# Gated DeltaNet and short convolution trunk: oldest conv tap first, carried columns copied after the silu, squares on ScalarE, new engine order

**Profile.** One profiled execution on the slowest core, in us unless ns is written; L12 is line 12 of the kernel. 1 busy time (PEld: TensorE's weight loads), 2 busy tenths in 40 slices (PEclk: granted clock), 3 DMA queues, 4 the chain that ended last, 5 costly groups with the idle time before them and its releaser, 6 DMA issues.

```text
span 1689.1 us, 43338 instructions; the slowest of 8 cores (1673.4 to 1689.1 us)
## 1 busy us (share of the span) xinstructions
PE 1515.5 (90%) x13372; PEld 844.3 (50%) x13372; DVE 1049.0 (62%) x1657; ACT 1011.1 (60%) x2354; POOL 945.8 (56%) x1697
## 2 busy tenths in 40 slices
PE   2668899899999898898997699999999999999997
PEld 2335556555555555565555434444444444444443
DVE  2657888888888887888887535553433343444221
ACT  4758999999999998999999724341111111111211
POOL 5657877778777877778777422223433333332233
PEclk9889999999999999999999978889999999999999
DMA  8433100100000102100006063354433131311242
GB/s 198 93 51 52 27 2 2 28 2 3 3 2 3 27 3 33 21 3 2 3 9 93 4 162 106 120 140 84 76 51 50 26 50 26 51 25 26 89 156 105
DMA packets 33533, 84.74 MB, mean 50 GB/s; under 512 B 3872, under 2 KB 4128, under 8 KB 33312
## 3 DMA queue, kind: packets, MB, share of 16 engines
q0 software_dynamic: 20496, 37.82, 15.0%
q1 hardware_dynamic: 12816, 44.15, 8.3%
HBM read 103.00 MB, written 16.78 MB: 71 GB/s over the span
## 4 chain that ended last, share of the span: by engine, by line
PE 72%; issue 9%; DVE 7%; ACT 5%; POOL 5%; DMA 2%; POOLq 1%; DVEq 0%; SPq 0%; ACTq 0%
PE psum L219 69%; DVE cacc L994 2%; PE psum L220 2%; DVE Mb L995 2%; DMA wn<-pre_norm_w 1%; DVE U L994 1%; ACT ex L652 1%; ACT X L652 1%; ACT L652 1%; DMA AQ<-x 1%; POOL kd L1443 1%; ACT rowsT L652 0%; ACT bv L652 0%; ACT yT L652 0%; ACT oj L652 0%
## 5 line engine op out<-in xcount | busy, mean ns | idle before, releaser
L994 DVE SCALAR_TENSOR_TENSOR cacc<-psum,gcw,cacc 128x512 f32<-128x512 f32 x384 | 282.8, 746 | 11.3 <-ACT cacc L652 1.4
L219 PE MATMUL psum<-yT,scwa 128*128 128x512 bf16 x1024 | 226.8, 384 | 1.5 <-ACT yT L961 1.5
L219 PE MATMUL psum<-yT,gw 128*128 128x512 bf16 x1024 | 222.3, 379 | 0.0
L652 ACT ACTIVATE scrB<-psum 128x512 f32<-128x512 f32 x64 | 38.2, 597 | 290.8 <-PE psum L219 290.7
L219 PE MATMUL psum<-hT,yT 128*128 128x512 bf16 x768 | 203.2, 406 | 4.2 <-POOLq L170 2.6
L994 DVE SCALAR_TENSOR_TENSOR U<-psum,E_l,U 128x512 bf16<-128x512 f32 x192 | 143.6, 748 | 63.2 <-PE psum L219 59.4
L219 PEld LDWEIGHTS psum<-yT,scwa 128*128 128x128 bf16 x1024 | 100.9, 99 | 125.4 <-issue 15.5
L995 DVE TENSOR_TENSOR sc_cu<-psum,scrA 128x512 f32<-128x512 f32 x64 | 44.2, 691 | 191.6 <-PE psum L219 188.6
L219 PEld LDWEIGHTS psum<-yT,gw 128*128 128x128 bf16 x1024 | 100.2, 98 | 120.8
L995 DVE TENSOR_TENSOR Mb<-psum,mask 128x512 bf16<-128x512 f32 x192 | 131.7, 686 | 46.2 <-PE psum L219 46.1
L994 DVE SCALAR_TENSOR_TENSOR sc_t<-sc_cu,sc_cw,sc_t 128x512 f32<-128x512 f32 x128 | 96.2, 751 | 72.6 <-POOL sc_t L1660 65.9
(11 more groups left out here) (167 smaller groups left out, 3571.6 us busy)
## 6 DMA issues: line engine op xcount, KB each, us to landing
xs<-x SPq DMA_DIRECT2D x16, 512.0 KB, 4.7
scwa<-w_sc POOLq DMA_DIRECT2D x32, 256.0 KB, 7.4
mid<-xs SPq DMA_DIRECT2D x16, 512.0 KB, 5.5
xs<-mid SPq DMA_DIRECT2D x16, 512.0 KB, 3.4
gw<-w_sc POOLq DMA_DIRECT2D x32, 256.0 KB, 7.0
out<-xs SPq DMA_DIRECT2D x16, 512.0 KB, 2.6
AQ<-x SPq DMA_DIRECT2D x8, 512.0 KB, 5.8
yT<-x SPq DMA_DIRECT2D x8, 512.0 KB, 6.0
```

The source lines that it names most:

```text
L219: mm = lambda out, l, r, start=True, stop=True: e.matmul(out, lhsT=l, rhs=r, start=start, stop=stop)
L652: act = lambda out, i, f, **kw: e.activation(out=out, in_=i, func=f, **kw)
L994: stt = lambda o, a, s, b, op0, op1: e.scalar_tensor_tensor(out=o, in0=a, scalar=s, in1=b, op0=op0, op1=op1)
```

**Old kernel.**

| | before |
|---|---|
| time, median of 3 | 1683.17 us (1682.32 to 1687.19) |
| profiled execution | 1690.99 us, span of its slowest core 1689.1 us |
| spans of the 8 cores | 1673.4 to 1689.1 us |
| TensorE busy | 1515.5 us, 90% |
| VectorE busy | 1049.0 us, 62% |
| ScalarE busy | 1011.1 us, 60% |
| GpSimd busy | 945.8 us, 56% |
| the chain that ended last | PE 72%, issue 9%, DVE 7%, ACT 5%, POOL 5% |

**Task.**

```python
def causal_depthwise_conv(x, w):
    width = w.shape[0]
    t = x.shape[1]
    xp = jnp.pad(x, ((0, 0), (width - 1, 0), (0, 0)))
    return sum(w[j] * xp[:, j:j + t] for j in range(width))

def gated_deltanet_mixer(h, w_in, conv_w, a_log, dt_bias, norm_w, w_out):
    proj = h @ w_in
    qkv, z, b_logit, a_logit = jnp.split(proj, [...], axis=-1)
    qkv = jax.nn.silu(causal_depthwise_conv(qkv, conv_w))
    q, k, v = jnp.split(qkv, [GDN_QK, 2 * GDN_QK], axis=-1)
    q, k = l2_normalize(q), l2_normalize(k)      # sum of squares over 128 channels of a head
    beta = jax.nn.sigmoid(b_logit)
    g = -jnp.exp(a_log) * jax.nn.softplus(a_logit + dt_bias)
    o = chunked_gated_delta_rule(q, k, v, g, beta)   # triangular solve per chunk, scan over chunks
    return (rms_norm(o, norm_w) * jax.nn.silu(z)) @ w_out

for i in range(2):
    h = rms_norm(x, pre_norm_w[i])
    x = x + rms_norm(mixer_i(h), post_norm_w[i])
```

**Patch.** The first tap is now the oldest one: ScalarE's `tap0` writes columns 3 to 514 of `cacc`, overwriting them, and VectorE adds taps 3, 2 and 1 onto it. The first three columns hold what the block before left over; GpSimd's `keep` copies them there after the silu of the tile that used the buffer before, in one copy of two pieces where both a save and a restore are due, and `carried` with its addition and its clearing is gone. The silu waits for the last tap alone. The first of the two GpSimd passes over the squares of q and k becomes a ScalarE activation (`qk_square`, 4 a window); the second, which splits off the low part, stays. The orders of all four engines' loops are rearranged, and the loop's beginning is moved, so that some work stands in the turn before; only pieces of that are shown.

```diff
@@ -83,8 +83,8 @@
         wz = gb_("wz", [128, 8, 512], BF16)
         kq = [gb_(f"kq{i}", [128, 4, 512], BF16) for i in range(3)]
         vt = [gb_(f"vt{i}", [128, 4, 512], BF16) for i in range(2)]
-        cacc = [gb_(f"cacc{i}", [128, 515]) for i in range(4)]
-        carry = gb_("carry", [128, 8, 3])
+        conv = gb_("conv", [128, 2084])
+        cacc = [conv[:, 12 + 515 * i:527 + 515 * i] for i in range(4)]
         sq = [gb_(f"sq{i}", [128, 512]) for i in range(2)]
         cssx = gb_("cssx", [128, 4, 4])
         lnv = gb_("lnv", [128, 4, 4])
...
```

Order of TensorE, two pieces:

```diff
                 if 0 <= w2 < NW:
                     s_prod(2 * w2 + 1, 0)
                     o_prod(2 * w2 + 1, 0)
                 if 0 <= w1 < NW:
                     ee(2 * w1 + 1, 1, 0)
+                    kk(2 * w1 + 1, 0)
+                    x_lv(2 * w1, 1)
                     q_lv(2 * w1, 1)
-                    x_lv(2 * w1, 1)
...
+                if 1 <= w0 < NW:
+                    c_half(8 * w0 + 2, 0)
+                    c_half(8 * w0 + 2, 1)
+                if 0 <= w1 < NW:
+                    m_lv(2 * w1, 3)
+                if 0 <= w2 < NW:
+                    ytr(2 * w2, 1)
+                if 0 <= w1 < NW:
+                    ktr(2 * w1, 0)
+                if 1 <= w0 < NW:
+                    c_half(8 * w0 + 3, 0)
+                if 0 <= w1 < NW:
+                    q_lv(2 * w1, 3)
+                    x_lv(2 * w1, 3)
+                if 0 <= w2 < NW:
+                    vv(2 * w2 + 1, 1)
+                if 1 <= w0 < NW:
+                    c_half(8 * w0 + 3, 1)
+                if 0 <= w1 < NW:
+                    m_lv(2 * w1, 4)
+                    kk(2 * w1 + 1, 1)
...
```

ScalarE: functions, and the start of its loop:

```diff
-            def tap3(u):
+            def tap0(u):
                 e.wait_ge(S("c_mm"), u + 1)
                 if u >= 4:
-                    e.wait_ge(S("cleared"), u - 3)
-                    e.wait_ge(S("silu"), u - 3)
+                    e.wait_ge(S("saved"), u - 3)
                 if u == 0:
                     e.wait_ge(S("early"), 1)
                     e.wait_ge(S("gcw"), 16)
-                act(cacc[u % 4][:, 0:512], gbank(("c", u)), AF.Copy, scale=gcw[:, 3, jcol(u):jcol(u) + 1]).then_inc(
-                    S("tap3"), 1)
+                act(cacc[u % 4][:, 3:515], gbank(("c", u)), AF.Copy, scale=gcw[:, 0, jcol(u):jcol(u) + 1]).then_inc(
+                    S("tap0"), 1)
 
             def silu(u):
                 w, i = divmod(u, 8)
-                if w % 4:
-                    e.wait_ge(S("carried"), u + 1 - 8 * (w // 4 + 1))
-                else:
-                    freed(e, ("c", u))
+                freed(e, ("c", u))
                 if i < 4 and w > 2:
                     e.wait_ge(S("o_mm"), 4 * (w - 2))
                 if i >= 4 and w > 1:
                     e.wait_ge(S("tr_mm"), 4 * (w - 1))
                 act(ctile(u), cacc[u % 4][:, 0:512], AF.Silu).then_inc(S("silu"), 1)
+
+            def qk_square(w, i):
+                e.wait_ge(S("silu"), 8 * w + i + 1)
+                if 4 * w + i >= 2:
+                    e.wait_ge(S("css_mm"), 4 * w + i - 1)
+                act(sq[i % 2][:], kq[w % 3][:, i, :], AF.Square).then_inc(S("sqf"), 1)
...
-                if 1 <= w1 < NW:
-                    silu(8 * w1 + 1)
-                    tap3(8 * w1 + 3)
                 if 0 <= w3 < NW:
                     vcopy(2 * w3 + 1, 1)
-                if 0 <= w2 < NW:
+                    ycopy(2 * w3, 1)
+                if 1 <= w1 < NW:
+                    tap0(8 * w1 + 3)
+                    silu(8 * w1 + 2)
+                    qk_square(w1, 0)
+                    qk_square(w1, 1)
+                if 0 <= w2 < NW:
+                    gexp(2 * w2, 0)
                     x_up(2 * w2, 4)
-                    gexp(2 * w2, 0)
+                if 1 <= w1 < NW:
+                    tap0(8 * w1 + 4)
+                    silu(8 * w1 + 3)
                 if 0 <= w3 < NW:
                     osquare(2 * w3 + 1, 1)
-                if 1 <= w1 < NW:
...
```

VectorE:

```diff
             def tap(u, k):
-                e.wait_ge((S("tap3"), S("tap2"), S("tap1"))[2 - k], u + 1)
+                e.wait_ge((S("tap0"), S("tap3"), S("tap2"))[3 - k], u + 1)
                 d = cacc[u % 4][:, 3 - k:515 - k]
                 i = stt(d, gbank(("c", u)), gcw[:, k, jcol(u):jcol(u) + 1], d, ALU.mult, ALU.add)
-                i.then_inc((gfree(("c", u)), S("tap1"), S("tap2"))[k], 1)
+                i.then_inc((gfree(("c", u)), S("tap2"), S("tap3"))[k - 1], 1)
...
```

GpSimd:

```diff
-            def carried(u):
-                w, i = divmod(u, 8)
-                ca = cacc[u % 4]
-                freed(e, ("c", u))
-                added = u + 1 - 8 * (w // 4 + 1)
-                if w % 4:
-                    e.wait_ge(S("saved"), u - 7)
-                    e.tensor_tensor(out=ca[:, 0:3], in0=ca[:, 0:3], in1=carry[:, i, :], op=ALU.add).then_inc(
-                        S("carried"), 1)
-                    e.wait_ge(S("carried"), added)
-                e.tensor_copy(out=carry[:, i, :], in_=ca[:, 512:515]).then_inc(S("saved"), 1)
-                e.wait_ge(S("saved"), u + 1)
-                e.memset(ca[:, 512:515], 0.0).then_inc(S("cleared"), 1)
+            def keep(u):
+                b, w, head = u % 4, u // 8, 12 + 515 * (u % 4)
+                slot, other = (3 * b, 2072 + 3 * b) if u // 4 % 2 == 0 else (2072 + 3 * b, 3 * b)
+                e.wait_ge(S("silu"), u + 1)
+                if u >= 4:
+                    e.wait_ge(S("saved"), u - 3)
+                three = lambda x: conv[:, x:x + 3]
+                two = lambda x, y: bass.AP(tensor=conv[:].tensor, offset=x, ap=((2084, 128), (y - x, 2), (1, 3)))
+                after = (u + 4) // 8
+                if (w + 1) % 4 and after % 4:
+                    low, high = min(slot, other), max(slot, other)
+                    if slot == low:
+                        i = e.tensor_copy(out=two(slot, head), in_=two(head + 512, other))
+                    else:
+                        i = e.tensor_copy(out=two(head, slot), in_=two(other, head + 512))
+                elif (w + 1) % 4:
+                    e.tensor_copy(out=three(slot), in_=three(head + 512))
+                    i = e.memset(three(head), 0.0)
+                elif after % 4:
+                    i = e.tensor_copy(out=three(head), in_=three(other))
+                else:
+                    i = e.memset(three(head), 0.0)
+                i.then_inc(S("saved"), 1)
 
             def square(w, i):
-                u = 8 * w + i
-                e.wait_ge(S("silu"), u + 1)
-                if 4 * w + i >= 2:
-                    e.wait_ge(S("css_mm"), 4 * w + i - 1)
-                k_ = kq[w % 3][:, i, :]
-                e.tensor_tensor(out=sq[i % 2][:], in0=k_, in1=k_, op=ALU.mult).then_inc(S("sqf"), 1)
                 e.wait_ge(S("sqf"), 4 * w + i + 1)
                 e.tensor_tensor(out=sqlo[i % 2], in0=sq[i % 2][:], in1=sqhi[i % 2], op=ALU.subtract).then_inc(
                     S("sq"), 1)
...
```

More of the change, by code:

```diff
@@ L505, in pe_program @@
                     x_lv(2 * w2 + 1, 1)
+                if 1 <= w1 < NW:
+                    css_one(w1, 3)
+                if 0 <= w2 < NW:
+                    ktr(2 * w2, 1)
+                    vv(2 * w2, 0)
+                    m_lv(2 * w2 + 1, 2)
+                if 1 <= w1 < NW:
+                    c_half(8 * w1 + 6, 0)
+                if 0 <= w2 < NW:
                     s_prod(2 * w2, 0)
-                    gg(2 * w2, 1)
-                    gg(2 * w2 + 1, 0)
-                    m_lv(2 * w2 + 1, 2)
+                    q_lv(2 * w2 + 1, 2)
+                    x_lv(2 * w2 + 1, 2)
                     o_prod(2 * w2, 0)
                 if 1 <= w1 < NW:
[L512 to L518, removed]
                     c_half(8 * w1 + 6, 1)
@@ L584, in pe_program @@
                     ee(2 * w1 + 1, 1, 0)
+                    kk(2 * w1 + 1, 0)
+                    x_lv(2 * w1, 1)
                     q_lv(2 * w1, 1)
-                    x_lv(2 * w1, 1)
+                if 1 <= w0 < NW:
+                    c_half(8 * w0 + 1, 0)
+                    c_half(8 * w0 + 1, 1)
+                if 0 <= w1 < NW:
+                    m_lv(2 * w1, 2)
+                if 0 <= w2 < NW:
+                    ks(2 * w2 + 1, 1)
+                if 0 <= w1 < NW:
+                    ee(2 * w1 + 1, 1, 1)
@@ new lines, in pe_program @@
+                if 0 <= w2 < NW:
+                    z_half(2 * w2 + 1, 1, 0)
+                    z_half(2 * w2 + 1, 1, 1)
+                if 0 <= w1 < NW:
+                    q_lv(2 * w1, 2)
+                    x_lv(2 * w1, 2)
+                if 1 <= w0 < NW:
[3 more added lines that the diff above has]
+                    m_lv(2 * w1, 3)
+                if 0 <= w2 < NW:
+                    ytr(2 * w2, 1)
+                if 0 <= w1 < NW:
+                    ktr(2 * w1, 0)
@@ new lines, in pe_program @@
+                if 1 <= w0 < NW:
+                    c_half(8 * w0 + 3, 0)
```

(198 more changed lines are left out.)

211 lines of the change are left out of this document (39 added, 172 removed).

**Outcome.** Faster: a run takes 1.0% less time than it did.

The kernel became faster: 1667.44 us (the median of 1667.35 and 1667.53) against 1684.01 us, a ratio of 0.9897 with a 95% interval of 0.9878 to 0.9915, which is 17 us. Executions in which one die showed a lower granted clock and took some per cent longer are left out of all times from here on; of the changed kernel's four they were two, 1781.52 and 1799.64 us.

A forecast was written before the change was run, and what follows sets the result against it. It took the in-order exchange between TensorE, VectorE and ScalarE, ScalarE nearest its limit, to set the loop's pace. About 12 us of waits go, 6 return: net -6 us in 610, -7 in the loop, 1676 us, range 1660 to 1699.

The forecast's parts named there:

- GpSimd was not the bound: Steady 610 us of the DeltaNet loop: GpSimd, busy 464.9 us, does not limit; shedding its work only brings its releases earlier.
- the 6 us for the steady part: Net gain forecast in the loop's steady 610 us: about 12 us of TensorE's waits go, 6 come back.
- The ceiling from ScalarE's idle time: Steady loop: 45 squares add 29 us to ScalarE, leaving 12 us idle; gain at most 2%, 14 us over the loop.
- A third of 35.5 us of TensorE's waits to go, half of that to come back: Steady 610 us: about 12 us of TensorE's waits go, 6 return as waits for a ScalarE 98% full.
- the four waits that it named: TensorE's waits in 610 us: masked product 11.8 us, bank from the taps 11.1, X 7.8, GpSimd's X 4.8.
- The way to the other side: ScalarE sets the pace and is not kept fed: window 54.6 instead of 53.7 us, about 1698 us; slower by over 0.3%: 0.32.
- The granted clock: Steady 610 us of the loop: all engines taken to run at the full granted clock.

**Why the prediction had the direction and missed the size.**

The prediction was for a gain of 7 us, to 1676 us, within 1660 to 1699 us. The kernel took 1667.44 us, a gain of 17 us (ratio 0.9897, 0.9878 to 0.9915): the direction and the range held, the gain was more than twice as large.

**The main cause.** The 17 us come from the start of the loop, from its first two windows, and from a later one in which GpSimd, besides its other work, issues weight loads. On core 4 the change took 15.0 us off: 4.4 us before the loop's first window (4.0 of them by taking that window's squares from GpSimd), 1.9 and 3.0 us in the first and second intervals between the windows' row copies, 3.9 us in the eleventh, the one with the loads, 1.1 us in the last, and 0.7 us in all else. The steady window hardly moved: a quiet one, the eighth, took 53.5 us before and 53.3 us after.

The gain needs two parts of the change together: the squares on ScalarE and the new order of the engines. With both changes of the arithmetic but the old order the kernel was 0.66% slower than before; with the new order but the squares back on GpSimd it was 0.74% slower; with all three it is 1.03% faster. So the order is worth 28 us once the squares are on ScalarE (1.0066 to 0.9897), and the squares 30 us once the order is new (1.0074 to 0.9897). Either part without the other makes the quiet window 1.4 us longer, 54.9 us; together they do not.

**"GpSimd was not the bound": the step that failed.** The prediction read GpSimd's load as a mean over 610 us, 464.9 us or 76%, and concluded that taking work off it only brings its releases earlier. It then went from a gain of 6 us in those 610 us to 7 us in the whole loop, which leaves 1 us for everything outside them. The runs show both to be wrong. Of the 15.0 us on core 4 some 10.4 lie outside: 4.4 at the start, 1.9, 3.0 and 1.1 us in the first, second and last intervals. The twelve intervals between gave 4.3 us, and 3.9 of these came from the eleventh alone. So the 6 us for the steady part were about right in size and wrong in place.

The mean hides the places where GpSimd's queue was late. Here is GpSimd in the eleventh interval of the kernel before (timeline of core 4: start, us, line, operation, and in brackets its idle time before):

```profile
657.43 0.20 POOL L1348 TENSOR_TENSOR cacc<-cacc,carry 128x3 f32<-128x3 f32 x1
657.76 0.19 POOL L1351 COPY carry<-cacc 128x3 f32<-128x3 f32 x1
658.06 0.10 POOL L1353 MEMSET cacc<- 128x3 f32 x1
658.64 0.60 POOL L1309 DMA_DIRECT2D gw<-w_gdn  x1 [0.47 <-PE psum L219]
659.26 0.77 POOL L1426 TENSOR_SCALAR_AFFINE_SELECT U<-AQ 128x512 bf16<-128x512 bf16 x1
...
666.74 0.64 POOL L1309 DMA_DIRECT2D gw<-w_gdn  x1 [0.76 <-issue]
667.39 0.76 POOL L1435 COPY X<-ident 128x512 bf16<-128x512 bf16 x1
```

Every weight load takes 0.60 to 0.65 us of GpSimd there, mostly with about 0.5 us of idling ahead of it. The loads sit between the carries and the resets, and the reset of X at 667.39 us is late. TensorE, in its own timeline, waits for it:

```profile
668.40 0.59 PE L219 MATMUL psum<-X,AQ 128*128 128x64 bf16 x8 [2.82 <-POOL X L1435]
```

Leaving those eight loads out of the kernel before took this interval from 57.5 to 53.4 us and 6 us off the kernel, which shows the cause for this interval. Taking the squares off GpSimd does nearly the same for it: in the kernel before it stood 4.0 us above the quiet one, with the squares alone on ScalarE 0.8 us, and with the convolution's change as well 0.2 us. The second interval is another case. Its eight loads stand in one row of 4.36 us, and it stood 2.9 us above the quiet one before and 3.4 us with the squares on ScalarE and nothing else. The convolution's change alone took 1.0 us off it, and with the new order it had the quiet one's length even with the squares on GpSimd (54.7 against 54.9 us). So the new order took most of the surplus there, and moving the squares took none; which engine's order did it was not tried. The Trainium skill (GPSIMD Engine Reference, "When to use GPSIMD") says that a DMA issued through GpSimd has its descriptors generated by cores of GpSimd itself; the trace agrees so far as each of these issues occupies GpSimd for 0.60 to 0.65 us in which nothing else of its queue runs.

**The ceiling from ScalarE's idle time: wrong as a ceiling for the kernel.** The prediction added the squares to ScalarE (45 at 0.64 us, 29 us; the 44 of the stretch on core 4 took 26.6 us) and took its remaining 12 us of idle time as the most that could be gained, 14 us over the loop. The squares' cost was near the forecast, and ScalarE came to 590.8 of 610 us where the sum gave 598. But the gain exceeded that ceiling, since most of it lay where GpSimd was late or the old order held TensorE up, and at the start, which no term of the sum held: putting only the first window's four squares on ScalarE made the kernel 3 us faster (0.9982) and brought the first column work of GpSimd from 88.5 to 84.5 us.

**A third of 35.5 us of TensorE's waits to go, half of that to come back.** This term came out near: it was 12 us to go, 6 to come back, net 6 in 610 us. On core 4 the four waits that it named sum to 37.1 us before and 23.2 us after, 13.9 us less, all other waits grew from 17.9 to 22.8 us, and the sum fell from 55.0 to 46.0 us, net 9.0. But they went otherwise than said. The masked product's wait (13.9 us on core 4) and GpSimd's X (4.5 to 0.3 us, of which 4.0 in the eleventh interval) went; the bank that the taps give back is waited for as long as before, at other matmuls (11.2 to 13.9 us), and so is X on ScalarE (7.5 to 9.0 us). A wait of 10.0 us for ScalarE's copy of the rows, which the prediction did not name, went as well.

**The way to the other side** was priced at 54.6 us a window and 1698 us, should ScalarE not be kept fed. Something like it happens without the new order: with the squares alone the quiet window was 55.1 us and the kernel took 1703.1 us, and TensorE waited 14.6 us in 610 us for ScalarE's copy of v, a wait that the traces of before and after do not have. The prediction priced the reordering only together with the shorter waits of the silu, inside the 6 us net; it decides between 1696 and 1667 us.

**The convolution's change** (oldest tap first, carried columns copied after the silu) was expected to bring little by itself. Alone in the kernel before it measured 0.9977, about 4 us. Fewer small operations on GpSimd are the likely reason, but the silus' waits and the places of the weight loads changed with them, and no run tells these apart.

**The granted clock.** The prediction took the clock as full from the mean of 610 us, 1.00. In shorter stretches it was not: in the profile before, TensorE's clock fell after the first interval on all eight cores, in one to five intervals each; after the change it stayed at 1.00 in every interval from the second on, on all eight. One such fall can be followed in the kernel before, stretches of core 4 around the wait just shown:

```profile
666.00:669.00 3.00, 0.60 (x10) 0.63 (x11) 0.00 (x0) 2.67 (x8) 2.26 (x3) 0.85 0.27 40
669.00:672.00 3.00, 3.00 (x25) 1.75 (x23) 1.73 (x5) 0.83 (x2) 2.86 (x4) 0.58 0.29 51
672.00:675.00 3.00, 2.60 (x62) 2.34 (x61) 2.51 (x4) 2.97 (x6) 2.73 (x6) 1.00 0.00 0
```

TensorE was busy for 0.60 of 3 us. Once it worked again it ran at the lower level, 1.2 GHz, for some 0.9 us of these three (0.85) and 2.5 us of the next (0.58 is the mean of 2.5 us at a half and 0.5 us at full speed). So the late X cost a wait and slower matmuls behind it. Long waits are not needed for it: on core 5 of the kernel before TensorE was idle three times between 358 and 361.1 us, for 0.97, 0.15 and 0.60 us, and the clock fell as well.

```profile
361.06 0.58 PE L219 MATMUL psum<-emask,ident 128*128 128x512 bf16 x1 [0.60 <-ACT rowsT L652]
```

```profile
358.00:361.00 3.00, 1.67 (x26) 1.36 (x26) 2.77 (x5) 2.43 (x6) 2.43 (x8) 0.98 0.01 5
361.00:364.00 3.00, 2.94 (x27) 2.14 (x28) 2.06 (x6) 2.61 (x8) 3.00 (x5) 0.50 0.00 0
```

That interval, the sixth of core 5, took 54.7 us, against 53.5 us on core 4 at 1.00; intervals at 0.97 were in most cases 1.0 to 1.4 us longer than the same one at 1.00 on another core. The new order no longer has either of the two longer waits in this place. Between the first and the last copy core 4 of before, with one such interval after the first, took 804.0 us, and core 6, with five, 811.7 us; after the change all cores took 793.4 to 796.6 us. So a part of the difference between these two executions is clock. The Trainium skill (TensorE: Matmul & The Clock Gate, "What's actually happening") says that the gate passes half or all of the pulses by how busy the array has lately been; the rows agree with both levels. How much of the 17 us is clock was not measured by a run of its own. Another part of the gap between the two profiled executions, 23.4 us on the slowest cores, is clock in a stage that the change does not touch: core 0 of before ran its output projection at 0.81 for 1000 to 1140 us and took 154.2 us from the first load of that stage to layer 1, against 144.9 us on core 2 of after.

**Open.** Why the quiet window has the same length with quite different waits is not settled. What shortened the first and the last interval, by 1.9 and 1.1 us, was not looked for. Nor was it tried which engine's new order matters most, since the four fit each other.

**What to carry to other kernels.**

Before calling an engine "not the bound" by its mean load, compare the length of successive turns of the loop: a turn that is 3 or 4 us longer than its neighbours has its own bound, and extra DMA issues on a compute engine are a likely one. But check with a run what each long turn is due to: of two long turns here one was shortened by leaving out its loads, the other mostly by the new order. Moving an operation to a fuller engine and reordering belong together: here either without the other lost 0.7%, the pair gained 1%. Price the start of the loop as well: four passes of 1.04 us taken there from the engine that prepares constants let the loop start 4.0 us earlier and made the kernel 3 us faster.

**What the runs showed of the hardware that was not expected.**

An issue of a 256 KB weight load on GpSimd took 0.60 to 0.65 us when it stood alone among other work, with some 0.5 us of idling ahead of it, but eight in a row took only 4.36 us, 0.55 us each with no gap:

```profile
142.01 4.36 POOL L1309 DMA_DIRECT2D gw<-w_gdn  x8
```

The squares of 128x512 bf16 tiles filled 0.61 us of ScalarE each in the old order (46 in 28.2 us) and 0.60 us in pairs in the new one (44 in 26.6 us), against 1.04 us on GpSimd; the mean length of a record, 0.655 and 0.695 us, is more, because records that follow each other closely overlap. A single wait of TensorE of 2.82 us was followed by some 3.4 us at half clock, on a core that had run at 1.00 in the nine intervals before, and on another core waits of 0.97, 0.15 and 0.60 us within 3.1 us were followed by a fall that lasted 3 us and more.
